# Three column tiles of 64, 32 and 32 instead of four of 32 for the large pairs of a mixture-of-experts kernel

## The chip, the cores and the metric

The kernel runs on one core of one Trainium2 chip. The metric is the time of one execution on the device, in microseconds (us). TensorE is called PE here, its weight loads PEld, VectorE DVE, ScalarE ACT, GpSimd POOL and SyncE SP.

## The reference

The program is two transformer blocks of two layers each, for 256 tokens of width 1024, in fp32. The first block (modulated norms, differential attention, a Fourier mixer, MLPs) is not touched. The second has attention or retention in each layer, and after it a mixture of experts, which is what matters here:

```python
def hier_moe(h, wr_g, br_g, wr_e, br_e, w_gu, w_down):
    ...
    pg, gi = lax.top_k(p_group, 1)
    e_in = jnp.einsum('tge,tg->te', e_logits, jax.nn.one_hot(gi[:, 0], N_GROUPS, dtype=F32))
    pv, pi = lax.top_k(jax.nn.softmax(e_in, axis=-1), TOP_K)
    gates = pg * pv / jnp.sum(pv, axis=-1, keepdims=True)
    expert_id = gi * EXPERTS_PER_GROUP + pi
    return grouped_experts(xf, expert_id, gates, w_gu, w_down).reshape(B, S, D)

    def expert_block(args):
        xb, e = args
        a, b = jnp.split(xb @ w_gu[e], 2, axis=-1)
        return (jax.nn.silu(a) * b) @ w_down[e]
```

Each layer has 32 experts; each token goes to two of them. `w_gu[e]` is 1024 x 1024 and `w_down[e]` 512 x 1024, so an expert has 6 MB of weights and a layer 32 x 6 MB.

## The kernel before

The dense parts come first: block one, then fox attention, experts of layer 0, retention, experts of layer 1, and a last norm. `experts(l)` on PE holds the code in question. The experts are worked off in 16 pairs per layer, in a loop on each engine (`Fori(0, PAIRS)`).

**Rows of a pair.** PE's array has 128 columns of weights. For a matmul here the stationary operand (the weights in PE's sense) is a tile of gathered tokens, `xg[:, k, cols]`, and what streams through is 512 columns of expert weights. The 128 columns are shared by the two experts of a pair. Ordinarily (`first_rows` = `SLOTS` = 64) columns 0 to 63 hold tokens of the first expert and 64 to 127 tokens of the second. Where one expert of a pair has more than 64 and at most 96 tokens and the other at most 32, `first_rows` is `LARGE` = 96: columns 0 to 95 go to the crowded expert and 96 to 127 to the other. I call that a large pair. DVE finds out which pairs are large from the router's counts, and PE reads it into a register at the start of the loop's body. Which tokens come to a pair depends on the input data alone.

**A matmul on some of the columns.** `free[half][cols, :]` is the output: partitions `cols` of one PSUM bank. `cols` are also the array's columns, so a matmul with a slice of 64 is a column tile of 128*64 (rows * columns) and one with a slice of 32 a tile of 128*32. `tiles_of[first]` lists the slices and, for each, which of the pair's two experts (`a`) supplies the streamed weights.

**The order on PE in the body of the loop.**
1. `project` (L953): up phase. For 8 `k` and 2 `half`, one matmul for each entry of `tiles_of`. After each odd `k` a piece of the buffers is free (`expert_used`).
2. `gather` (L940) for the next pair, turns of the hidden tile and of the pick matrix (L978, L973), `add_up` (L985) of the pair before.
3. `down` (L965): down phase. For 4 `f` and 2 `half`, one matmul for each entry of `tiles_of`.

**The weights.** `pieces` holds just one pair: 12 pieces of 1 MB, six indices j with two experts each; j of 0 to 3 is gate and up (`expert_w_gu`), 4 and 5 is down. `both_in` makes PE wait for the piece. SP (L478, `load_experts`) issues the load of piece j of the next pair as soon as PE has used piece j of this one (`sp.wait_ge(expert_used, ...)`), so the transfers queue up behind one another in the order of j.

All matmuls of L953 and L965 are plain fp32; each leaves two records of a weight load and a matmul in the trace.

Of the kernel before, what the change touches and what calls it, by code (L numbers as in the profile page):

```python
# [22 lines left out]
P = 128  # L23
# [20 lines left out]
UNIT = 32  # L44
SLOTS = P // 2
LARGE = SLOTS + UNIT
# [79 lines left out]
def build(nc, A, out):  # L126
# [4 lines left out]
    with ExitStack() as ctx:  # L131
# [403 lines left out]
        def _(pe):  # L535
# [343 lines left out]
            def experts(l):  # L879
# [55 lines left out]
                def gather(half, source):  # L935

                    for k in range(4 * half, 4 * half + 4):
                        for tt in range(TT):
# [3 lines left out]
                    return last  # L942

                tiles_of = {SLOTS: [(slice(0, SLOTS), 0), (slice(SLOTS, P), 1)],
                            LARGE: [(slice(UNIT * x, UNIT * (x + 1)), int(x == 3)) for x in range(4)]}

                def project(rows, loaded, used=None, first=SLOTS):

# [103 lines left out]
                for q in range(4):  # L1052
                    mm(total[q][:, 0:2], ident, zrow[:, 0:2], start=False, stop=True).then_inc(tile_ready, 1)

            experts(0)

            rms_norm("ret_norm")
# [33 lines left out]
            for g in range(2):  # L1091
                eight = slice(KT * g, KT * (g + 1))
                by_rows("ret_out", g, TILES["ret_out"], 8, columns(rgate_high[:, eight], rgate_low[:, eight]),
                        lambda j: pe.wait_ge(S("rgate_low"), KT * g + 2 * j + 2), g == 0, g == 1)
            experts(1)

            rms_norm("final_norm")
# [1332 lines left out]
```

## Time and profile before

| | us |
|---|---|
| median of 3 runs | 2171.54 |
| lowest, highest | 2169.99, 2181.39 |
| the profiled execution: its time | 2169.99 |
| the profiled execution: its span, first to last instruction | 2168.1 |
| PE busy | 2018.2 (93%) |
| PEld busy | 1472.2 (68%) |
| DVE, ACT busy | 919.7, 713.7 |
| HBM read | 600.74 MB |

Times in rows are us from the span's start. The loop of layer 0 lies between 948 and 1414 us, that of layer 1 between 1677 and 2143 us. A record's duration on PE is modelled, and records of different tiles overlap; a sum of durations is no time.

### The profile page before, as it was taken

The numbers are of one execution on the slowest core, as the hardware profiler recorded it, in microseconds if no ns is written. First come the engines' busy times: TensorE is split into PE (matmuls) and PEld (weight loads), VectorE is DVE, ScalarE is ACT, GpSimd is POOL, SyncE is SP. The second block draws the span as 40 slices with busy tenths as digits, with TensorE's granted clock in tenths as the row PEclk, the third lists the DMA queues.
The fourth block names the chain that finished last, engine by engine and source line by source line (L and its number), as shares of the span: only waits on it lengthen the run. The fifth ranks groups of instructions, "written<-read, shape, count | busy, mean of one in ns | idle before, by whom it ended". The sixth has DMA issues, their size and how long they took to land.

```text
span 2168.1 us, 32711 instructions
## 1 busy us (share of the span) xinstructions
PE 2018.2 (93%) x12968; PEld 1472.2 (68%) x12969; DVE 919.7 (42%) x1529; ACT 713.7 (33%) x1108; POOL 80.5 (4%) x119
## 2 busy tenths in 40 slices
PE   7997899998999998889999999989998999999997
PEld 5876799987999897854443444479997444434444
DVE  4876677755643544542221221246555122212212
ACT  3434355243553355521111111144353111111112
POOL 0110111100100200000000000000000000000000
PEclk9999999999999999989999999989998999999999
DMA  9731389912654252489999999925265999999994
GB/s 363 263 140 39 117 301 328 342 52 78 236 192 175 97 165 70 195 348 403 421 422 422 422 422 422 395 73 190 83 235 212 373 422 422 422 422 422 421 422 177
DMA packets 108112, 603.19 MB, mean 278 GB/s; under 512 B 10078, under 2 KB 10532, under 8 KB 58868
## 3 DMA queue, kind: packets, MB, share of 16 engines
q1 hardware_dynamic: 95872, 559.39, 65.2%
q0 software_dynamic: 11872, 42.35, 5.3%
q8 instruction: 70, 1.15, 0.2%
q10 hardware_dynamic: 276, 0.13, 0.0%
q14 instruction: 22, 0.18, 0.0%
HBM read 600.74 MB, written 1.05 MB: 278 GB/s over the span
## 4 chain that ended last, share of the span: by engine, by line
PE 62%; DMA 26%; DVE 5%; ACT 4%; issue 2%; SPq 1%; DVEq 0%; ACTq 0%
DMA expert_w<-in_expert_w_gu 25%; PE bank L953 11%; PE bank L561 10%; PE bank L562 10%; PE bank L563 10%; PE bank L591 4%; PE bank L965 4%; PE bank L940 2%; PE bank L985 1%; DMA dense_w<-in_ada_w 1%; PE bank L571 1%; PE bank L570 1%; PE bank L572 1%; ACT w_high L431 1%; PE bank L641 1%
## 5 line engine op out<-in xcount | busy, mean ns | idle before, releaser
L953 PE MATMUL bank<-expert_w,work 128*64 128x512 f32 (+1 forms) x2240 | 459.2, 598 | 49.1 <-DMA expert_w<-in_expert_w_gu 45.4
L953 PEld LDWEIGHTS bank<-expert_w,work 128*64 128x64 f32 (+1 forms) x2240 | 153.2, 133 | 349.4 <-issue 349.4
L438 DVE TENSOR_TENSOR w_low<-dense_w,w_high 128x2048 fp32r<-128x2048 f32 x112 | 256.0, 2290 | 212.3 <-ACT w_high L431 211.6
L431 ACT ACTIVATE w_high<-dense_w 128x2048 fp32r<-128x2048 f32 x120 | 228.8, 1913 | 319.4 <-DMA dense_w<-in_mlp_w 194.4
L965 PE MATMUL bank<-expert_w,work 128*64 128x512 f32 (+1 forms) x1120 | 226.7, 595 | 0.0
L2119 DVE TENSOR_TENSOR work<-work,bank 128x512 f32<-128x512 f32 x32 | 22.0, 688 | 389.1 <-ACT work L1429 389.1
L965 PEld LDWEIGHTS bank<-expert_w,work 128*64 128x64 f32 (+1 forms) x1120 | 70.0, 132 | 132.7 <-issue 128.5
L1429 ACT ACTIVATE work<-bank 128x512 f32<-128x512 f32 x32 | 19.1, 598 | 425.8 <-PE bank L953 425.8
L561 PE MATMUL bank<-u_pairs_mlp,w_high 128*128 128x256 f32 x512 | 146.0, 285 | 6.0 <-ACT u_pairs_mlp L1154 6.0
L562 PE MATMUL bank<-u_pairs_mlp,w_low 128*128 128x256 f32 x512 | 145.6, 284 | 0.0
L563 PE MATMUL bank<-u_pairs_mlp,w_high 128*128 128x256 f32 x512 | 145.5, 284 | 0.0
L561 PE MATMUL bank<-hidden_pairs,w_high 128*128 128x256 f32 x512 | 144.9, 283 | 0.0
L562 PE MATMUL bank<-hidden_pairs,w_low 128*128 128x256 f32 x512 | 144.9, 283 | 0.0
L563 PE MATMUL bank<-hidden_pairs,w_high 128*128 128x256 f32 x512 | 144.9, 283 | 0.0
L2133 DVE SCALAR_TENSOR_TENSOR y_low<-bank,small,y_high 128x512 fp32r<-128x512 f32 x64 | 45.1, 746 | 226.3 <-ACT y_high L1441 226.3
L561 PE MATMUL bank<-u_pairs,w_high 128*128 128x256 f32 x448 | 130.3, 291 | 9.4 <-DVE u_pairs L1564 5.3
L940 PE MATMUL bank<-pick,hn_high 128*128 128x128 f32 x544 | 128.0, 282 | 6.2 <-DVE pick L2090 3.9
L1441 ACT ACTIVATE y_high<-bank,small 128x512 fp32r<-128x512 f32 x64 | 40.6, 685 | 276.3 <-PE bank L965 276.3
L940 PEld LDWEIGHTS bank<-pick,hn_high 128*128 128x128 f32 x544 | 106.5, 196 | 35.4 <-issue 35.4
L563 PE MATMUL bank<-u_pairs,w_high 128*128 128x256 f32 x448 | 129.1, 288 | 0.0
L562 PE MATMUL bank<-u_pairs,w_low 128*128 128x256 f32 x448 | 129.0, 288 | 0.0
L940 PE MATMUL bank<-pick,hn_low 128*128 128x128 f32 x544 | 126.6, 280 | 0.0
(393 smaller groups left out, 3939.8 us busy)
## 6 DMA issues: line engine op xcount, KB each, us to landing
expert_w<-in_expert_w_gu SPq DMA_DIRECT2D x256, 1024.0 KB, 23.0
expert_w<-in_expert_w_down SPq DMA_DIRECT2D x128, 1024.0 KB, 18.9
dense_w<-in_mlp_w SPq DMA_DIRECT2D x64, 1024.0 KB, 5.4
dense_w<-in_ret_w_in SPq DMA_DIRECT2D x24, 1024.0 KB, 5.2
u<-in_ada_w POOLq DMA_DIRECT2D x40, 512.0 KB, 5.9
work<-in_ada_w POOLq DMA_DIRECT2D x40, 512.0 KB, 6.3
dense_w<-in_fox_w_in SPq DMA_DIRECT2D x16, 1024.0 KB, 5.1
dense_w<-in_w_in SPq DMA_DIRECT2D x12, 1024.0 KB, 7.6
```

Of the source, the lines that this page charges most:

```text
L431: nc.scalar.activation(HIGH_OF[at], dense_w[:, at % RING], ACT.Copy, scale=scale).then_inc(S("w_high_ready"), 1)
L438: ins = nc.vector.tensor_tensor(w_low[:, at % RING], dense_w[:, at % RING], high, ALU.subtract)
L561: mm(out[:, 0:SEQ], w[:, c], high[:, k, :], start=start, stop=False)
L562: mm(out[:, 0:SEQ], w_rest[:, c], high[:, k, :], start=False, stop=False)
L563: return mm(out[:, 0:SEQ], w[:, c], low[:, k, :], start=False, stop=stop)
L591: last = mm(bank(t)[:, 0:SEQ], weights, src[:, k, :], start=k == 0, stop=k == tiles - 1)
L940: last = mm(free[2 + half][:, (k % 4) * P:(k % 4 + 1) * P], x[:, tt, k * P:(k + 1) * P], source[:, tt, :], start=tt == 0 and x is hn_high, ...
L953: last = mm(free[half][cols, :], rows[:, k, cols], pieces[:, k // 2, a, k % 2, half * 512:(half + 1) * 512], start=k == 0, stop=k == KT - 1)
L965: last = mm(free[2 + half][cols, :], hidT[:, f, cols], pieces[:, (KT + f) // 2, a, f % 2, half * 512:(half + 1) * 512], start=f == 0, stop ...
L1441: fn(y_high[:, half * 512:(half + 1) * 512], free[2 + half][:, :], ACT.Copy, scale=slot_w).then_inc(done, 1)
L2119: V.tensor_tensor(hid, sil, free[1][:, :], ALU.mult).then_inc(done, 1)
L2133: last = V.scalar_tensor_tensor(y_low[:, eight], free[2 + half][:, :], slot_w, y_high[:, eight].bitcast(f32), ALU.mult, ALU.subtract)
```

## The change

For a large pair the 96 columns of the crowded expert were three tiles of 32; now they are one of 64 and one of 32. The 32 columns of the other expert stay one tile. `project` and `down` loop over `tiles_of[first]` as before and issue three matmuls where they issued four. Ordinary pairs (`SLOTS`) keep their two tiles of 64.

```diff
                 tiles_of = {SLOTS: [(slice(0, SLOTS), 0), (slice(SLOTS, P), 1)],
-                            LARGE: [(slice(UNIT * x, UNIT * (x + 1)), int(x == 3)) for x in range(4)]}
+                            LARGE: [(slice(0, SLOTS), 0), (slice(SLOTS, LARGE), 0), (slice(LARGE, P), 1)]}
```

## Rows read from the trace of the kernel before

**Rows 1.** The page, part 4: shares of the chain that ended last, by engine.

```profile
PE 62%; DMA 26%; DVE 5%; ACT 4%; issue 2%; SPq 1%; DVEq 0%; ACTq 0%
```

**Rows 2.** Groups by shape on PE: xcount | busy us, mean ns | idle before.

```profile
L953 PE MATMUL bank<-expert_w,work 128*64 128x512 f32 x1856 | 416.2, 599 | 42.8 <-DMA expert_w<-in_expert_w_gu 39.3 <-issue 3.5
...
L953 PE MATMUL bank<-expert_w,work 128*32 128x512 f32 x384 | 43.1, 594 | 6.3 <-DMA expert_w<-in_expert_w_gu 6.1 <-issue 0.2
L965 PE MATMUL bank<-expert_w,work 128*32 128x512 f32 x192 | 21.2, 594 | 0.0
```

**Rows 3.** Windows: stretch, length, busy us (x records) by engine, PEclk, DMA share, GB/s.

```profile
1175.50:1205.40 29.90, 27.78 (x248) 12.49 (x247) 6.19 (x17) 4.90 (x9) 0.00 (x0) 1.00 1.01 422
...
1235.20:1265.30 30.10, 27.75 (x248) 12.46 (x246) 6.20 (x17) 4.96 (x10) 0.00 (x0) 1.00 1.01 422
1265.30:1294.90 29.60, 27.74 (x246) 12.90 (x247) 6.20 (x17) 4.83 (x9) 0.00 (x0) 1.00 1.01 422
```

**Rows 4.** The chain of waits, 960 to 1140 us: start us, us, what.

```profile
1027.34 7.02 PE bank L965 x32
...
1054.49 7.02 PE bank L965 x32
...
1088.65 13.97 PE bank L953 x64
...
1103.29 25.32 DMA expert_w<-in_expert_w_gu
```

**Rows 5.** The chain of waits, 1140 to 1300 us.

```profile
1158.56 3.67 PE bank L953 x16
...
1162.90 25.36 DMA expert_w<-in_expert_w_gu
...
1277.87 3.67 PE bank L953 x32
```

**Rows 6.** Timeline of PE: start us, us, merged records [idle before <-releaser].

```profile
1145.63 7.04 PE L953 MATMUL bank<-expert_w,work 128*64 128x512 f32 x32
...
1175.56 7.07 PE L953 MATMUL bank<-expert_w,work 128*32 128x512 f32 x64
1183.40 3.64 PE L953 MATMUL bank<-expert_w,work 128*32 128x512 f32 x32 [0.77 <-DMA expert_w<-in_expert_w_gu]
...
1235.19 7.07 PE L953 MATMUL bank<-expert_w,work 128*32 128x512 f32 x64
...
1265.33 7.07 PE L953 MATMUL bank<-expert_w,work 128*32 128x512 f32 x64 [0.24 <-issue]
...
1407.17 7.09 PE L965 MATMUL bank<-expert_w,work 128*64 128x512 f32 x32
```

**Rows 7.** Timeline of PEld, weight loads across a border without change of width.

```profile
1145.21 0.14 PEld L953 LDWEIGHTS bank<-expert_w,work 128*64 128x64 f32 x2 [0.28 <-issue]
1145.64 0.14 PEld L953 LDWEIGHTS bank<-expert_w,work 128*64 128x64 f32 x2 [0.29 <-issue]
```

**Rows 8.** Timeline of PEld, borders with a change of width: 64 to 32, 32 to 64.

```profile
1174.61 0.14 PEld L965 LDWEIGHTS bank<-expert_w,work 128*64 128x64 f32 x2 [0.29 <-issue]
1175.56 0.16 PEld L953 LDWEIGHTS bank<-expert_w,work 128*32 128x32 f32 x8 [0.81 <-issue]
1176.02 0.13 PEld L953 LDWEIGHTS bank<-expert_w,work 128*32 128x32 f32 x4 [0.30 <-issue]
...
1204.39 0.13 PEld L965 LDWEIGHTS bank<-expert_w,work 128*32 128x32 f32 x4 [0.30 <-issue]
...
1205.87 0.17 PEld L953 LDWEIGHTS bank<-expert_w,work 128*64 128x64 f32 x2 [0.26 <-issue]
```

**Rows 9.** DMA issues of expert weights: KB each, us from issue to landing.

```profile
expert_w<-in_expert_w_gu SPq DMA_DIRECT2D x256, 1024.0 KB, 23.0
expert_w<-in_expert_w_down SPq DMA_DIRECT2D x128, 1024.0 KB, 18.9
```

**Rows 10.** L953 from 1290 us on: duration ns min/median/max, first and last start us, forms.

```profile
L953 PE MATMUL bank<-expert_w,work x1280: 592/592/1114, 1294.9 to 2129.4; 128*64 128x512 f32 x183
```

## The prediction

> **What bounds the kernel now.** I read the page first. Its chain gives 62% to PE and 26% to DMA, nearly all of that to expert weights [rows 1]. Those are averages over stages, so I looked for the stages that the edit reaches. It touches only the entry `LARGE` of `tiles_of`, which `project` (L953) and `down` (L965) use for a pair whose `first_rows` is 96. The groups kept apart by shape tell how often that is: 384 matmul records of L953 and 192 of L965 are 128*32, all others 128*64 [rows 2, 10]. One fp32 matmul leaves two records (an ordinary up phase has 8 k x 2 halves x 2 tiles = 32 matmuls and 64 records, and 29 x 64 = 1856). A large up phase has 16 x 4 x 2 = 128, so there are 3 large pairs among 32. The timeline finds them at 1175.56, 1235.19 and 1265.33 us, all in layer 0 [rows 6]; four ordinary pairs follow there, from 1294.9 us on [rows 10] every 29.8 us. The granted clock is 1.00 in each of their stretches, the level of 2.4 GHz [rows 3].
>
> What a pair costs comes from the chain of waits, in two windows. Early in the layer it runs through PE alone, and a pair takes 1054.49 - 1027.34 = 27.15 us [rows 4]. From 1103.29 us on it runs through the weights of the next pair: each stretch of transfers is 25.3 us long and PE's part between two of them 3.7 us, and a pair takes (1277.87 - 1158.56) / 4 = 29.83 us [rows 4, 5]. The queues move 422 GB/s there [rows 3]. PE stands still twice in every up phase [rows 6]. So around the large pairs PE has 29.83 - 27.15 = 2.68 us to spare per pair, and the transfers set the pace.
>
> **How a step runs today.** A step is one k and one half of the 1024 outputs. Weight loads of one tile width come in groups 0.43 us apart (exactly (7.04 - 0.59) / 15 = 0.429, from 32 records in 16 groups [rows 6, 7]). With 64-wide tiles a group holds two loads, with 32-wide tiles four [rows 7, 8]. So the tiles of one width run side by side, and an ordinary step of two tiles and a large step of four both take two groups, 0.858 us: 7.04 and 7.07 us for eight steps [rows 6].
>
> **The change, part by part.** *Removed*: one 32-wide matmul of four per step, 2 records. It ran beside the others, so its removal gives PE nothing. It would give the kernel nothing in any case while the transfers set the pace. *Added*: the tiles of a step now have two widths, first 64, then 32 and 32, and the next step begins with 64 again. So there are two changes of width per step. The trace of before never has two widths on different columns at once, but it shows changes of width at the borders of phases. Where 64-wide work follows 64-wide work across a border, the loads run on ahead (the L953 load at 1145.21 us is issued in the midst of L965's matmuls) [rows 7]. Where the width changes, no load runs ahead: from 64 to 32 the loads of L953 wait until 1175.56 us. Three group distances take 1176.02 - 1174.61 = 1.41 us instead of 1.29, so this change costs 0.12 us. From 32 to 64 they take 1205.87 - 1204.39 = 1.48 us, so 0.19 us [rows 8].
>
> I read that as follows: at a change of width PE finishes what is under way before it takes the next instruction. Then the 64-wide tile of a step runs alone (its two records, 2 x 0.429), the two 32-wide ones run together (2 x 0.429), and two changes come on top. The row alone can't prove it: there every column of the old width is used again by the new one, while in the changed step the columns are disjoint. The Trainium skill speaks to this difference: "TensorEngine Tiling (Array Packing)", section "Key Properties", says that changing the tiling mode, not just the tile, drains TensorE; by that rule the step is four groups and two changes, and the sum is the one below. I use it for nothing else.
>
> Step: 4 x 0.429 + changes. Measured changes add up to 0.31 us at most (0.12 + 0.19); I take 0.28, because a few hundredths of the 32-to-64 one may belong to the branch between the phases. More per step than now: 0.858 + 0.28 = 1.14 us. A large pair has 16 steps up and 8 down, 24 in all: 27.3 us. Three pairs: 82 us of PE time.
>
> *What absorbs it.* PE's spare time does, but only once. With PE late, the transfers wait for PE to free their pieces, and no longer PE for them. From the first large up phase at 1175.56 us to the last down phase at 1407.17 us [rows 6] are 231.6 us: seven pairs of 29.83 us and the up phase of an eighth. PE's waits lie in the up phases, so eight of them are absorbed: 8 x 2.68 = 21.4 us. Net: 82 - 21.4 = +60.5 us.
>
> *Does PE then meet new waits for transfers?* A down piece lands 18.9 us after its issue, a gate-and-up piece 23.0 us [rows 9], though at 422 GB/s one takes 2.5 us: each stands in the queue for some 14 us or more. After the last large pair, whose lateness is far above that, the transfers are therefore at least some 12 to 14 us ahead of PE. Four ordinary pairs eat 4 x 2.68 = 10.7 us of it. That this holds is shown early in the layer, where the chain has PE alone through four pairs up to 1088.65 us [rows 4]. If it failed, at most 10.7 us of the 21.4 would not be absorbed.
>
> *Past the loop.* The next stage's loads and normalisation start from the loop's end, where PE and not a queue sets the time, so nothing gives the delay back. From 1294.9 us to the end all 1280 records of L953 are 64 wide, those of layer 1 among them [rows 10], so layer 1 stays as it is. DVE and ACT work 6.2 and 4.9 us of each pair's 29.8 [rows 3] and don't come in. SP only waits longer for pieces.
>
> *The unknown cost, from both sides.* Lower bound: changes of width cost nothing, only the side-by-side running is lost: 24 x 0.858 = 20.6 us, three times 61.8, less 21.4: +40. Upper bound: each change also lays open the tail of a matmul (0.592 - 0.429 = 0.163 us [rows 10]) and a weight load (0.14 us [rows 7]), 0.30 in all: 24 x (0.858 + 0.60) = 35.0, three times 105, less 21.4: +84.
>
> The sum stands against the profiled execution's own 2169.99 us (span 2168.1). The median of the runs is 2171.54, 1.5 us above it. 2170 + 60.5 = 2230.5; I say 2231.
>
> **The rivals.** *All three tiles run side by side* (not slower). The place is the step of a large pair. A 64-wide tile on columns 0 to 63 never meets the 32-wide ones on 64 to 95 and 96 to 127, and from step to step each column keeps its width. What the borders show might be only that old and new widths overlap there. Then a step stays at 0.858 us, the transfers go on setting the pace and the time is 2170 to 2172. It decides as long as the step grows by less than 2.68 / 24 = 0.11 us. For it: tiles of one width do run side by side, though two records of one tile must follow each other [rows 7, 8]. Against it: at a change of width no load at all runs ahead. The Trainium skill's "TensorE: Matmul & The Clock Gate", section "The mechanism", describes loads pulled ahead of running matmuls where the groups don't conflict, which by itself would leave this case open. Chance 17%.
>
> *Partial overlap*: the first 32-wide records start beside the second 64-wide one, or half of the changes vanish. One group and one change more, 0.429 + 0.14 = 0.57 us: 24 x 0.57 x 3 = 41, less 21.4: 2190. Nothing in the rows shows it. Chance 4%.
>
> *All three one after the other*: six groups and two changes, 2.57 + 0.28 - 0.86 = 2.0 us more per step: 24 x 2.0 x 3 = 144, less 21.4: 2293. Against it: four 32-wide loads in one group today [rows 8]. Chance 4%.
>
> *Nothing changes because no pair is large*: excluded by the 384 and 192 records [rows 2].
>
> **How the numbers follow.** The forecast (one width at a time) has 75%, with its own range +40 to +84, 2210 to 2254. This range alone leaves out more than 2 in 10. The largest block outside it is the side-by-side case, so the range reaches down to it: 2168 to 2256. It leaves out the fully serial case and some tail. What a measurement of this kernel can tell from no change is about 0.5%, 11 us. Slower by more than that: 75 + 4 + most of 4, 82%. Same: the side-by-side case less a tail, 16%. Faster: 2%, since even a free large step buys nothing while the transfers set the pace.
>
> **What would show it.** L953 should have 29 x 64 + 3 x 96 = 2144 records and L965 29 x 32 + 3 x 48 = 1072. In a large up phase the 64-wide record should stand alone, the 32-wide ones in pairs, with load groups up to 0.43 us and then 0.5 to 0.6 us apart. A large up phase should be some 32 us and a large down phase some 16 us long, with no wait for transfers in the up phases from 1175 us on, and GB/s below 422 in the slices of the large pairs. Layer 1 should be the same, only later. It is wrong if the three tiles of a step start within some 20 ns of each other, if a change inside a step costs far from 0.14 us, or if waits for transfers come back in the last four pairs of layer 0.

## The result and the profile after

| | before | after |
|---|---|---|
| median of 4 runs, us | 2173.5 | 2234.41 |
| lowest to highest | 2169.99 to 2181.39 | 2225.4 to 2237.7 |
| the profiled execution, us | 2169.99 | 2224.55 |
| its span | 2168.1 | 2222.7 |

The ratio is 1.0268, 95% interval 1.0225 to 1.0312. The kernel is 2.7% slower, about 58 us.

The groups by shape on PE answer to [rows 2]; the columns are the same.

```profile
L953 PE MATMUL bank<-expert_w,work 128*64 128x512 f32 x1952 | 464.8, 599 | 31.9 <-DMA expert_w<-in_expert_w_gu 28.3 <-issue 3.6
L965 PE MATMUL bank<-expert_w,work 128*64 128x512 f32 x976 | 231.3, 596 | 0.0
...
L953 PE MATMUL bank<-expert_w,work 128*32 128x512 f32 x192 | 50.5, 605 | 0.0
...
L965 PE MATMUL bank<-expert_w,work 128*32 128x512 f32 x96 | 25.2, 605 | 0.0
```

1952 + 192 = 2144 and 976 + 96 = 1072 records, as many as three large pairs with three tiles a step give. The 32-wide records of L953 are half as many, yet busy longer than before (50.5 against 43.1 us): they now run two at a time where four ran, so there are as many groups as before, and after every two of them comes the 64-wide tile, whose time this row does not count. The waits for transfers ahead of L953 fell from 45.4 us (39.3 and 6.1 [rows 2]) to 28.3 us.

The weight loads of a large pair's up phase, from the timeline of PEld, answer to [rows 8]:

```profile
1177.28 0.14 PEld L953 LDWEIGHTS bank<-expert_w,work 128*32 128x32 f32 x4 [0.81 <-issue]
1178.26 0.19 PEld L953 LDWEIGHTS bank<-expert_w,work 128*64 128x64 f32 x2 [0.84 <-issue]
1179.26 0.14 PEld L953 LDWEIGHTS bank<-expert_w,work 128*32 128x32 f32 x4 [0.81 <-issue]
```

A row with x4 has both loads of both 32-wide tiles, a row with x2 both loads of the 64-wide one. The widths take turns, each has about 0.99 us to itself, and no load of one width comes in the other's time. A step is 1179.26 - 1177.28 = 1.98 us, where it was 0.86. Four groups of 0.429 are 1.72 of it. The two changes of width are the other 0.27. How it divides depends on what is compared. By the starts of these load rows it is 0.98 - 0.86 = 0.12 from 32 to 64 wide and 1.00 - 0.86 = 0.14 from 64 to 32. By the starts of the second matmul record of each width (1177.73, 1178.74 and 1179.72 us) it is 1.01 - 0.86 = 0.15 and 0.98 - 0.86 = 0.12.

The chain of waits, 1150 to 1300 us, answers to [rows 5]:

```profile
1131.96 25.35 DMA expert_w<-in_expert_w_gu
1157.31 0.14 issue
1157.45 3.65 PE bank L953 x16
...
1167.49 7.02 PE bank L965 x32
1174.51 31.61 PE bank L953 x96
1206.12 3.72 PE bank L940 x32
...
1212.52 15.88 PE bank L965 x48
1228.39 13.88 PE bank L953 x64
```

Up to the first large pair it ends in transfers, from there on it is PE alone. A large up phase is 31.6 us and a large down phase 15.9 us long. A large pair takes 1228.39 - 1174.51 = 53.88 us.

The same chain, 1300 to 1500 us, shows the last large pair and the four ordinary ones after it:

```profile
1309.57 31.76 PE bank L953 x96
...
1363.61 13.88 PE bank L953 x64
...
1418.05 13.73 PE bank L953 x64
...
1445.20 13.73 PE bank L953 x64
...
1465.33 7.04 PE bank L965 x32
```

No transfer is on it. The ordinary pairs take 27.15 us, as in [rows 4], and not 29.83. So the lead of the transfers lasts to the end of the layer. The windows of the first large pair, the ordinary one after it, the next two large pairs and the four ordinary ones show why it can last, and the price for the queues (columns as in [rows 3]):

```profile
1174.30:1228.30 54.00, 54.00 (x200) 14.25 (x197) 6.19 (x17) 4.89 (x9) 0.00 (x0) 1.00 0.87 359
1228.30:1255.50 27.20, 27.20 (x152) 13.12 (x151) 6.19 (x17) 4.89 (x9) 0.00 (x0) 1.00 0.96 395
1255.50:1309.50 54.00, 54.00 (x200) 14.25 (x197) 6.19 (x17) 4.89 (x9) 0.00 (x0) 1.00 0.67 267
1309.50:1363.50 54.00, 54.00 (x200) 14.30 (x198) 6.19 (x17) 4.89 (x9) 0.00 (x0) 1.00 0.61 233
1363.50:1470.00 106.50, 106.50 (x592) 51.61 (x592) 24.78 (x68) 19.56 (x36) 0.00 (x0) 1.00 0.90 374
```

The queues fall to 359, 267 and 233 GB/s where they moved 422. They wait for PE to free pieces: SP, which issues the loads, waited for PE 369.4 us between 970 and 1480 us, against 302.0 us between 970 and 1420 us before. The granted clock is 1.00 in all five, so the clock has no part in it.

The sum of it: from the first large up phase to the last down phase of layer 0 the timeline has 231.6 us before and 290.9 us after (1174.34 to 1465.26), +59.3. Layer 1's loop is 459.0 and 457.9 us long. The profiled spans differ by only 54.6 us, because this execution reached the first large pair 1.2 us earlier, and its layer 1 and the end after it were 1.0 and 2.5 us shorter. The edit changes nothing that runs in these stretches.

### The profile page after: what moved, and what is told of

Read it like the earlier page. It is cut to its first block, busy times and chain, and to the rows that moved or that the text cites. A ratio compares the mean times of both kernels' runs of the same rounds, so it can differ in the third digit from the quotient of the medians.

```text
span 2222.7 us, 32423 instructions
## 1 busy us (share of the span) xinstructions
PE 2093.5 (94%) x12824; PEld 1473.4 (66%) x12825; DVE 919.7 (41%) x1529; ACT 713.5 (32%) x1108; POOL 80.5 (4%) x119
## 4 chain that ended last, share of the span: by engine, by line
PE 72%; DMA 17%; DVE 4%; ACT 4%; issue 2%; SPq 0%; ACTq 0%; DVEq 0%
PE bank L953 16%; DMA expert_w<-in_expert_w_gu 16%; PE bank L561 10%; PE bank L562 10%; PE bank L563 10%; PE bank L965 7%; PE bank L591 4%; PE bank L940 4%; PE bank L985 2%; PE bank L571 1%; PE bank L570 1%; PE bank L572 1%; PE bank L641 1%; DMA dense_w<-in_w_in 1%; DVE work L1557 1%
## 5 line engine op out<-in xcount | busy, mean ns | idle before, releaser
L953 PE MATMUL bank<-expert_w,work 128*64 128x512 f32 (+1 forms) x2144 | 508.8, 600 | 31.9 <-DMA expert_w<-in_expert_w_gu 28.3
L953 PEld LDWEIGHTS bank<-expert_w,work 128*64 128x64 f32 (+1 forms) x2144 | 154.1, 135 | 380.4 <-issue 380.4
L965 PE MATMUL bank<-expert_w,work 128*64 128x512 f32 (+1 forms) x1072 | 253.4, 597 | 0.0
L1429 ACT ACTIVATE work<-bank 128x512 f32<-128x512 f32 x32 | 19.1, 598 | 457.9 <-PE bank L953 457.9
```

What stands on the lines that cost most here:

```text
L953: last = mm(free[half][cols, :], rows[:, k, cols], pieces[:, k // 2, a, k % 2, half * 512:(half + 1) * 512], start=k == 0, stop=k == KT - 1)
L965: last = mm(free[2 + half][cols, :], hidT[:, f, cols], pieces[:, (KT + f) // 2, a, f % 2, half * 512:(half + 1) * 512], start=f == 0, stop ...
```

## The experiments

Each is compared with runs of the kernel before on the same chip. "Loop stretch" is the time from the first large up phase to the last down phase of layer 0 in the profiled execution (before 231.6 us, after the change 290.9 us).

**Fewer changes of width, the same matmuls: twice per k.** In `project`, and in `down` alike:

```diff
+                def widths_of(first):
+                    tiles = tiles_of[first]
+                    return [tiles[:1], tiles[1:]] if first == LARGE else [tiles]
...
                     for k in range(KT):
                         both_in(k, loaded)
-                        for half in range(2):
-                            for cols, a in tiles_of[first]:
-                                last = mm(free[half][cols, :], rows[:, k, cols], pieces[:, k // 2, a, k % 2, half * 512:(half + 1) * 512],
+                        for wide in widths_of(first):
+                            for half in range(2):
+                                for cols, a in wide:
+                                    last = mm(free[half][cols, :], rows[:, k, cols], pieces[:, k // 2, a, k % 2, half * 512:(half + 1) * 512],
```

> The changed kernel, but in a large pair the tiles of one width are issued together over the two halves of a k: 64, 64, then 32, 32, 32, 32. Same matmuls, half as many changes of width. Theory (PE holds one width at a time; a change costs 0.134 us on average, 0.27 us for the two of a step): the 64-wide tiles still run alone, so a k takes 8 x 0.429 + 0.27 = 3.70 us instead of 3.97; a large up phase 29.1 us instead of 31.2; a large pair costs 12 x (1.716 + 0.27) = 23.8 us more than an ordinary one; net of 21.4 us absorbed the kernel is 50 us slower than before, about 2223 us. Rival A (the cost hangs on each narrow tile or record and not on changes of width): as the changed kernel, +60 us, 2233 us. Rival B (nearly all of the cost is in the changes): twice 1.13 us per k halves, +19 us, 2193 us.

Measured: 2221.04 us against 2171.69, ratio 1.0221 (1.0192 to 1.0249), 48 us. The loop stretch is 281.3 us, +49.6. From the chain of waits:

```profile
1180.15 29.46 PE bank L958 x96
...
1216.00 14.81 PE bank L971 x48
1230.81 13.88 PE bank L958 x64
```

A large pair takes 50.66 us.

**Fewer still: twice per piece index.**

```diff
-                    for k in range(KT):
-                        both_in(k, loaded)
...
+                    for k0 in range(0, KT, 2):
+                        both_in(k0, loaded)
+                        for wide in widths_of(first):
+                            for k in (k0, k0 + 1):
+                                for half in range(2):
+                                    for cols, a in wide:
+                                        last = mm(free[half][cols, :], rows[:, k, cols], pieces[:, k // 2, a, k % 2, half * 512:(half + 1) * 512],
                         if used is not None:
-                            last.then_inc(used, 1)
+                            last.then_inc(used, 2)
```

> As the one before, but tiles of one width are issued together over a whole piece index, two k and two halves; a quarter of the changes of width of the changed kernel. Theory: 6 x (4 x 0.858 + 0.27) = 22.2 us per large pair, less 21.4 us absorbed once: +45 us, about 2219 us; large up phase 28.0 us. With the changed kernel and the run above this gives a line over the number of changes whose value at no change at all is the loss of side-by-side running alone, 20.6 us per large pair. Rival A: +60 us. Rival B: +0 us (7 us per large pair, all absorbed).

Measured: 2216.63 us against 2171.69, ratio 1.0197 (1.0169 to 1.0224), 43 us. The loop stretch is 276.4 us, +44.8. From the chain of waits:

```profile
1180.88 28.39 PE bank L959 x96
...
1215.67 14.27 PE bank L973 x48
1229.94 13.88 PE bank L959 x64
```

A large pair takes 49.06 us. With 24, 12 and 6 turns from one width to the other and back it takes 53.88, 50.66 and 49.06 us. The differences are 3.22 us for 12 turns and 1.60 us for 6, both times 0.27 us for a turn (two changes). Carried on to no turn at all, a large pair takes 49.06 - 6 x 0.267 = 47.5 us, 20.3 more than an ordinary one of 27.15. The prediction's lower bound, the lost side-by-side running alone, was 24 x 0.858 = 20.6. So a quarter of a large pair's extra time lies in the changes and three quarters in the 64-wide tile's running alone. Rivals A and B both fall.

**Only 32-wide tiles, in all pairs.**

```diff
-                tiles_of = {SLOTS: [(slice(0, SLOTS), 0), (slice(SLOTS, P), 1)],
+                tiles_of = {SLOTS: [(slice(UNIT * x, UNIT * (x + 1)), x // 2) for x in range(4)],
                             LARGE: [(slice(UNIT * x, UNIT * (x + 1)), int(x == 3)) for x in range(4)]}
```

> The kernel before, but with four 32-wide tiles in ordinary pairs too (experts 0, 0, 1, 1), so that no tile of 64 is left in any pair and twice as many matmuls are issued in 29 pairs. Theory: tiles of one width run side by side whatever their number; an ordinary up phase that waits for nothing stays 13.3 us from first to last record, a pair 27.15 us, and the time is that of before, 2170 to 2175 us. Rival C (what costs is the narrow tile, or the number of instructions, not the mixture): each step of an ordinary pair grows as the large ones did in the changed kernel; 29 pairs at up to 27 us more, over 2800 us.

Measured: 2186.03 us against 2171.69, ratio 1.0057 (1.0035 to 1.0079). Against rival C the expectation holds: nothing near 2800 us, and an up phase of ordinary pairs without waits stays as long as it was. The timeline of PE has it first in the kernel before, then in this one:

```profile
1007.04 13.90 PE L953 MATMUL bank<-expert_w,work 128*64 128x512 f32 x64
...
1013.93 13.94 PE L953 MATMUL bank<-expert_w,work 128*32 128x512 f32 x128 [0.27 <-issue]
```

From the chain of waits of this kernel, 1000 to 1070 us:

```profile
1006.66 7.00 PE bank L965 x64
1013.66 0.27 issue
...
1034.27 7.00 PE bank L965 x64
```

But the 12 us were not expected; the time lies outside the 2170 to 2175 us given. Two things differ. A pair takes 27.61 us here (1034.27 - 1006.66) and not 27.15; the loss is between a down phase and the next up phase, though both are 32 wide. It costs nothing later, where transfers set the pace: the loop of layer 0 is 458.0 us long, 458.8 before. The second is the entry of the loop. The chain of waits at the entry in layer 1, in this kernel:

```profile
1673.22 5.85 PE bank L940 x32
1679.07 4.87 issue
1683.94 1.92 PE bank L953 x5
1685.86 1.05 issue
1686.91 16.24 PE bank L953 x123
1703.15 2.42 issue
1705.57 7.06 PE bank L940 x32
```

and in the kernel before:

```profile
1670.47 5.16 PE bank L940 x32
1675.63 1.73 issue
1677.36 16.63 PE bank L953 x64
1694.00 3.72 PE bank L940 x32
```

PE stands 4.9 us ahead of its first expert matmul instead of 1.7, waiting for nothing that the profile shows, and the gather after the first up phase takes 7.06 us and not 3.72. The windows from 1703 to 1710 and from 1710 to 1716 us have a granted clock of 0.66 and 0.54 there; in the kernel before it is 1.00 from 1687 us to the end of that gather.

**The 32-wide tiles in one layer alone**, to see which of the two it is. The edit is the one above with a condition on the layer:

```diff
-                tiles_of = {SLOTS: [(slice(0, SLOTS), 0), (slice(SLOTS, P), 1)],
+                tiles_of = {SLOTS: [(slice(UNIT * x, UNIT * (x + 1)), x // 2) for x in range(4)] if l == 0 else [(slice(0, SLOTS), 0), (slice(SLOTS, P), 1)],
```

> The kernel before with four 32-wide tiles in ordinary pairs of layer 0 alone. The run with both layers came out 0.57% (12 us) slower than before, against an expected nothing. Its profile shows no lost time in steps (0.858 us each), but longer stretches labelled issue ahead of the first up phase (6.3 us in layer 0, 1.8 us before) and a first pair of layer 1 that is 9.6 us longer with the clock at 0.5 to 0.7. Theory G (the doubled number of instructions in the loop's body costs PE's sequencer time when the loop is entered, and the clock falls where PE pauses): layer 0 costs about 4 to 5 us, 2177 us, and its steps stay at 0.858 us. Rival H (the extra time is scattered, from slower steps or borders inside the loop): the stretch from the first up phase to the last down phase of layer 0 gets longer than 459 us by 5 us or more.

Measured: 2177.29 us against 2173.51, ratio 1.0018 (1.0003 to 1.0033). The wait at the entry of layer 0 is 5.4 us, and from its first up phase to its last down phase are 457.0 us. So layer 0 is as theory G has it, and rival H falls. But the entry of layer 1, whose tiles are 64 wide as before, has a wait of 5.0 us too, which theory G does not explain.

> The same in layer 1 alone. Theory G: the entry of layer 1's loop shows the long issue stretch and the slow first pair again; 5 to 12 us slower than before, 2177 to 2184 us, and layer 0 is as before. Chance (the slow first pair was a matter of that one execution): the stretch from first up to last down phase of layer 1 is 459 us as before, and 2172 to 2177 us.

Measured: 2174.6 us against 2173.51, ratio 1.0011 (0.9996 to 1.0026), not to be told from no change. The wait at the entry of layer 1 is 4.9 us again, but the loop is 457.9 us long and the first pair as fast as before (23.1 us from up to down phase). So theory G's slow first pair did not come, and it needs something more than 32-wide tiles in layer 1.

**The all-32 kernel once more.**

> The all-32 kernel once more for a second profile. If both layers together bring on the slow first pair of layer 1 (its up phase stopping for 1 us, the clock at 0.66 and 0.54 in the gather), it is there again: 32.6 us from the first up phase to the first down phase of layer 1, loop stretch 468 us. If it was a matter of that execution: 23 us and 458 us, and the stretches labelled issue ahead of the first up phases are still 5 to 6 us.

Measured: 2186.15 us, 2176.35 before on the same chip, one run of each. The first pair of layer 1 takes 29.5 us from up to down phase, the loop 464.5 us, somewhat less than in the first profile (32.6 and 467.8 us). So it comes back when both layers are 32 wide, in both profiles, and in neither profile with one layer alone. The waits ahead of the first up phases are 5.3 and 4.6 us. Both of them (3 to 4.5 us more than before in each layer) and this pair (9.6 us in the first profile, 6.5 in the second) add up to 17 and 13 us, enough for the 12 us.

The trace shows where PE stands at an entry. PE's sequencer has to jump over the code of `pe.If(n_more > 0)` (L1009), which no pair here needs. This is the record of that branch in the all-32 kernel, then in the kernel before, with its shortest, median and longest duration in ns:

```profile
L1009 PEldq COMPARE_BRANCH  x32: 208/208/4985, 950.2 to 2128.6; - x32
...
L1009 PEldq COMPARE_BRANCH  x32: 208/208/467, 947.6 to 2111.5; - x32
```

The long ones are the first of each layer: 4.99 and 3.57 us in the all-32 kernel, 0.47 and 0.43 us before, and 0.21 to 0.22 us in every later turn of the loop. The difference is the whole of the longer entry.

When the branch is slow is known, but not why. All six entries into a loop with 32-wide ordinary pairs have a wait of 4.6 to 6.3 us. Those with ordinary pairs as before have 1.7 to 1.8 us in both layers of seven kernels and in layer 0 of the one with a 32-wide layer 1, but 5.0 us in layer 1 of the kernel with a 32-wide layer 0. The kernel below has 1.8 us in layer 0 and 4.6 in layer 1. In all eight long ones the branch takes 3.3 to 5.0 us, in the sixteen short ones 0.35 to 0.5 us. It goes with more instructions on PE, in the loop or ahead of it, but not with the tiles of the loop alone.

**All pairs mixed.**

```diff
-                tiles_of = {SLOTS: [(slice(0, SLOTS), 0), (slice(SLOTS, P), 1)],
+                tiles_of = {SLOTS: [(slice(0, SLOTS), 0), (slice(SLOTS, LARGE), 1), (slice(LARGE, P), 1)],
```

> The changed kernel with ordinary pairs mixed too: 64 for the first expert, 32 and 32 for the second; 32 mixed pairs instead of 3. Theory: each pair takes 54.0 us, as the mixed ones of the changed kernel; per layer the stretch from the first up phase to the last down phase is 15 x 54.0 + 38.1 = 848 us instead of 459, and the last down phase is 9 us longer: +398 us per layer, +796 in both, about 2970 us. Transfers never set the pace. Rival D (the cost came from large pairs being something else, e.g. their branch or their order of experts): far less, below 2300 us.

Measured: 2982.06 us against 2171.69, ratio 1.372 (1.368 to 1.377), 808 us. From the chain of waits, 1100 to 1300 us:

```profile
1118.79 31.76 PE bank L953 x96
...
1156.94 15.88 PE bank L965 x48
1172.82 31.76 PE bank L953 x96
```

Each pair takes 54.03 us, the loops 850 and 851 us. Cutting the second expert's tile of 64 into two of 32, a width that costs nothing by itself, doubles the pair's time. Rival D falls.

**The mixture in one phase alone.** `project` or `down` keeps the list of before:

```diff
+                four_of = {SLOTS: tiles_of[SLOTS], LARGE: [(slice(UNIT * x, UNIT * (x + 1)), int(x == 3)) for x in range(4)]}
...
-                            for cols, a in tiles_of[first]:
+                            for cols, a in four_of[first]:
```

In the first run `project` takes `four_of`, so the mixture is in the down phase:

> Large pairs use 64, 32, 32 in the down phase alone and four 32-wide tiles in the up phase. Theory: 8 steps x 1.127 us = 9.0 us per large pair, 27.0 us in three. PE's spare time of 2.68 us lies in the up phases; seven of them follow the first large down phase, so 18.8 us are absorbed: +8 us, about 2182 us, and waits for transfers of some 2.5 us remain only where PE is on time. Rival E (PE's lateness is not absorbed, since a late PE delays the transfers in step): +27 us, 2200 us.

Measured: 2182.05 us against 2175.34, ratio 1.0026 (1.0004 to 1.0047), 6 us. The loop stretch is 239.8 us, +8.2. From the chain of waits, 1175 to 1330 us:

```profile
1168.10 25.35 DMA expert_w<-in_expert_w_gu
1193.45 0.14 issue
1193.59 3.64 PE bank L954 x32
...
1203.63 15.88 PE bank L966 x48
1219.51 13.88 PE bank L954 x64
```

In the second `down` takes it:

> Large pairs use 64, 32, 32 in the up phase alone and four 32-wide tiles in the down phase. Theory: 16 steps x 1.127 = 18.0 us per large pair, 54.1 in three, less 8 x 2.68 = 21.4: +33 us, about 2206 us. With the run above it tests that the absorption is there once in each kernel: the two gains over before add up to 41 us and not to the 60 us of the changed kernel. Rival E: +54 us, 2227 us; the two add up to 81 us.

Measured: 2202.74 us against 2175.34, ratio 1.0137 (1.0105 to 1.0169), 30 us. The loop stretch is 264.6 us, +33.0. The chain has 31.6 us for a large up phase and 7.0 us for a large down phase, and PE alone from the first large pair on.

The two stretches together are 41.2 us longer than before, against 59.3 us for both phases in one kernel. The missing 18 us are PE's spare time, which each kernel can use up only once. Rival E asked for 27 and 54.

**The third tile left out.**

```diff
-                            LARGE: [(slice(0, SLOTS), 0), (slice(SLOTS, LARGE), 0), (slice(LARGE, P), 1)]}
+                            LARGE: [(slice(0, SLOTS), 0), (slice(SLOTS, LARGE), 0)]}
```

> The changed kernel without the third tile of large pairs: the 32 columns of the less crowded expert are left out, so its output lacks that expert in three pairs. Only 64 and 32 are left in a step. Theory (PE runs one width at a time; the two 32-wide tiles ride side by side): a step takes the same 1.985 us and the kernel the same +60 us, about 2233 us. Rival F (part of the cost is the third tile, e.g. because 32-wide tiles after a change run one after another): a step is up to 0.86 us shorter and the kernel up to 60 us faster than the changed one.

Measured: 2228.39 us against 2175.34, ratio 1.0249 (1.0207 to 1.0291). The loop stretch is 290.4 us. The timeline of PEld, one load row per tile width as above:

```profile
1180.38 0.14 PEld L953 LDWEIGHTS bank<-expert_w,work 128*32 128x32 f32 x2 [0.81 <-issue]
1181.35 0.19 PEld L953 LDWEIGHTS bank<-expert_w,work 128*64 128x64 f32 x2 [0.84 <-issue]
1182.35 0.14 PEld L953 LDWEIGHTS bank<-expert_w,work 128*32 128x32 f32 x2 [0.81 <-issue]
```

A step is 1.97 us with one 32-wide tile and 1.98 with two. The second one rides free, and what costs is that two widths are there at all. A 64-wide tile on columns 0 to 63 and a single 32-wide one on 64 to 95 have no column in common and still take turns. Rival F falls.

## Why the prediction was right, point by point

- *Bound and place.* Three large pairs, all in layer 0, and layer 1 unchanged: shown by the record counts, by the chain of waits and by layer 1's loop of 459.0 and 457.9 us.
- *One width at a time on disjoint columns.* This was the open step, given 75%. The load rows of the changed kernel and the run without the third tile show it. "TensorEngine Tiling (Array Packing)" of the Trainium skill, section "Key Properties", which says that a change of the tiling mode drains TensorE, agrees with these rows. The side-by-side rival's step of 0.86 us was measured as 1.98.
- *The step.* Forecast 1.14 us more than before, measured 1.98 - 0.86 = 1.12 (1.97 - 0.86 = 1.11 without the third tile). Large up phase forecast at some 32 us and down phase at 16: 31.6 and 15.9.
- *The price of a change.* 0.28 us a step forecast, 0.27 measured, by the load rows and by the line over 24, 12 and 6 turns. The two borders it was read from hold up as well. Between the second matmul records on either side, the border from 64 to 32 wide takes 1176.02 - 1175.03 = 0.99 us and that from 32 to 64 wide 1205.86 - 1204.82 = 1.04 us; the same two changes inside a step take 0.98 and 1.01 us. So the "few hundredths" that I laid to the branch between the phases are 0.03 us, and the 0.19 [rows 8] was for the most part the change itself.
- *The load rows.* One sign was not as forecast. The two load groups of a width do not stand 0.43 us apart inside a step: both loads of a tile come within 0.06 us, and the loads of the other width follow 0.98 to 1.00 us after the first. Only the matmuls' own starts show the two passes, 0.45 to 0.48 us apart. The length of a step does not hang on it.
- *What absorbs it.* 82 - 21.4 = +60.5 forecast for the loop, +59.3 measured. That the spare time counts once is shown by the pair of kernels with one mixed phase (+8.2 and +33.0, forecast +8 and +33).
- *No new waits for transfers.* Forecast from the time a piece stands in the queue. The four ordinary pairs after the last large one run at 27.15 us with PE alone on the chain.
- *The sum.* 2231 us forecast, 2234.41 measured; by ratio 58 us more, 60.5 forecast.

What missed was among the expectations: the all-32 kernel came out 0.57% slower, 2186 us where 2170 to 2175 were expected. The steps were as forecast; the borders between phases and the entries of the loops were not thought of. And the slow first pair did not come back with 32-wide tiles in layer 1 alone.

## What to carry to other kernels

Keep the column tiles that PE runs in one stretch all of one width, even if that takes more matmuls: four 32-wide ones took 0.86 us a step, 64, 32 and 32 took 1.98 (fp32, 512 streamed columns). Where widths must be mixed, issue all of one width and then all of the other; each change cost 0.13 us here, but running alone cost the larger part, 0.86 us a step. Count an engine's spare time ahead of a transfer-bound loop before pricing an edit, and count it once for the whole stretch and not once for each cause.

## What the runs showed of the hardware that I had not expected

- Where two consecutive phases are both 32 wide, the border from the down phase to the next up phase costs about 0.45 us (27.61 against 27.15 us a pair), while with 64-wide tiles it costs nothing. The sequencer's records show why: with 64-wide tiles (the kernel before) it is through its branches and waits 0.9 us ahead of the first load of the up phase (1005.72 and 1006.61 us), with 32-wide tiles only at 1013.87 us, and the load follows at 1013.90. It has twice as many matmuls to issue in the same PE time, and no lead is left.
- The entry into the expert loop takes PE 4.6 to 6.3 us and not 1.8 in all six entries with 32-wide ordinary pairs, and in two of the others, both in layer 1 behind a layer 0 with more matmuls. The time lies in the first run of one branch, 3.3 to 5.0 us where later ones take 0.21 to 0.23. With both layers 32 wide the first pair of layer 1 also runs with the clock partly near half and takes 6.5 to 9.6 us more, in both profiles of that kernel and in neither with one layer alone. The cause of both stays open.
